# The first block of input weights, split in two halves, with its products ordered high part first

**Profiler page.** The page is one execution under the profiler, slowest core; times in us unless marked ns, Lnnn a source line. Parts: engine busy times, 40 slices in busy tenths (PEclk is TensorE's granted clock), DMA queues, the critical chain, the costliest instruction groups (busy, mean ns, idle before and its releaser), DMA issues.

```text
span 1672.0 us, 27426 instructions
## 1 busy us (share of the span) xinstructions
PE 1590.9 (95%) x10756; PEld 1472.2 (88%) x10756; DVE 779.8 (47%) x1682; ACT 464.9 (28%) x948; POOL 415.9 (25%) x388
## 2 busy tenths in 40 slices
PE   6999999999999998789999999999999999999984
PEld 6986799999996665578789999999999999999983
DVE  2008599999816652454554313223133231332347
ACT  3336523212226562253252111111111111111013
POOL 3520155222200001115394112221122211222004
PEclk8999999999999998999999999999999999999997
DMA  5220231133216107024202111101111011110002
GB/s 168 59 60 15 64 99 56 52 95 98 70 48 232 34 20 228 27 78 159 76 1 76 51 51 51 52 26 51 52 51 51 27 51 51 51 51 26 26 1 104
DMA packets 116781, 110.38 MB, mean 66 GB/s; under 512 B 15906, under 2 KB 101542, under 8 KB 116658
## 3 DMA queue, kind: packets, MB, share of 16 engines
q1 hardware_dynamic: 116658, 108.61, 20.7%
HBM read 88.61 MB, written 19.95 MB: 65 GB/s over the span
## 4 chain that ended last, share of the span: by engine, by line
PE 52%; DVE 2%; issue 1%; ACT 0%; DVEq 0%
PE bank L1623 30%; PE bank L1601 15%; PE bank L1404 6%; DVE y_tm L1835 1%; DVE stats L1810 1%; PE bank L1544 0%; DVE y_tm L1838 0%; PE bank L1767 0%; DVE y_acc L1609 0%; PE bank L1031 0%; PE bank L1000 0%; PE bank L1038 0%; ACT y_tm L1785 0%; DVE moments L1816 0%; DVE moments L1827 0%
## 5 line engine op out<-in xcount | busy, mean ns | idle before, releaser
L1623 PE MATMUL bank<-x_split,gate_up_split 128*128 128x352 f32 x3168 | 510.8, 323 | 2.8 <-issue 1.5
L1623 PEld LDWEIGHTS bank<-x_split,gate_up_split 128*128 128x128 f32 x3168 | 507.3, 188 | 3.7 <-issue 2.1
L2082 PE MATMUL bank<-w_split,xT_split 128*128 128x256 f32 (+1 forms) x2160 | 273.8, 285 | 8.4 <-POOL w_split L2288 8.0
L2082 PEld LDWEIGHTS bank<-w_split,xT_split 128*128 128x128 f32 (+1 forms) x2160 | 258.9, 181 | 14.5 <-issue 9.1
L1601 PE MATMUL bank<-hidden_split,weight_split 128*128 128x352 f32 x1584 | 258.6, 324 | 9.0 <-DVE y_acc L1609 6.9
L1601 PEld LDWEIGHTS bank<-hidden_split,weight_split 128*128 128x128 f32 x1584 | 255.6, 189 | 10.2 <-DVE y_acc L1609 7.8
L1694 DVE TENSOR_TENSOR hidden<-silu,bank 128x352 f32<-128x352 f32 x66 | 34.4, 522 | 413.0 <-ACT silu L1664 412.9
L1729 POOL TENSOR_TENSOR gate_up_split<-gate_up,gate_up_split 128x2048 fp32r<-128x2048 f32 x22 | 104.3, 4739 | 379.0 <-ACT gate_up_split L1656 379.0
L1609 DVE TENSOR_TENSOR y_acc<-y_acc,bank 128x352 f32<-128x352 f32 x264 | 137.3, 521 | 108.9 <-PE bank L1601 107.6
L2380 DVE TENSOR_SCALAR_CACHE_REDUCE chosen<-scores,level 128x384 uint8<-128x384 f32 (+2 forms) x198 | 174.3, 942 | 1.2
L2140 PE MATMUL bank<-xT_split,w_split 128*128 128x352 f32 x864 | 138.8, 323 | 1.2 <-ACT feature_stage L2253 1.2
(11 more groups left out here) (256 smaller groups left out, 1586.0 us busy)
## 6 DMA issues: line engine op xcount, KB each, us to landing
w_unit<-in_w_in_dram SPq DMA_DIRECT2D x16, 1024.0 KB, 5.6
gate_up<-in_w_gate_dram SPq DMA_DIRECT2D x22, 512.0 KB, 4.0
gate_up<-in_w_up_dram SPq DMA_DIRECT2D x22, 512.0 KB, 5.3
down_weight<-in_w_down_dram SPq DMA_DIRECT2D x11, 1024.0 KB, 4.9
scratch_dram<-feature_stage SPq DMA_DIRECT2D x36, 176.0 KB, 1.9
scores<-in_x_prompt_dram SPq DMA_DIRECT2D x8, 512.0 KB, 5.2
out_dram<-stage SPq DMA_DIRECT2D x32, 128.0 KB, 1.7
out_weight<-in_w_out_dram SPq DMA_DIRECT2D x16, 256.0 KB, 6.4
```

The source lines that it names most:

```text
L1623: mm = pe.matmul(PS[2 * c + w][:, 0:CH], gs[u][:, a, w, k, :], xs[:, b, k, c * CH:(c + 1) * CH], start=(k == 0 and (a, b) == PARTS[0]), st ...
L2082: mm = pe.matmul(bank[0:rows(i), 0:HALF], xs1[:, a, k, tile_cols(i)], w[:, b, k, :], start=(k == 0 and (a, b) == PARTS[0]), stop=(k == KD ...
```

**Starting point.**

| | before |
|---|---|
| time, median of 3 runs (lowest to highest) | 1681.45 us (1681.18 to 1682.91) |
| the profiled execution's own time | 1674.11 us |
| its span in the profile | 1672.0 us |
| PE busy | 1590.9 us (95%) |
| DVE, ACT, POOL busy | 779.8, 464.9, 415.9 us |
| mean granted clock of PE | 0.983 |
| the 48 matmuls of the first two token tiles | 8.08 us, from 18.27 us on |
| one split of a weight unit: ACT high part, POOL low part | 1.91 us, 4.49 us (first unit) |

**Computes.**

```python
z = jnp.einsum('btd,de->bte', x, w_in).astype(jnp.float32)
mq, mk, mv, mo, mi, mf, aq, ak, av, iq, ik, iw = jnp.split(z, split_points, axis=-1)
...
x = layer_norm(ALPHA * x + mix @ w_out, ln1_g, ln1_b)
ff = (jax.nn.silu(x @ w_gate) * (x @ w_up)) @ w_down
return layer_norm(ALPHA * x + ff, ln2_g, ln2_b)
```

**Modification.** For the first unit alone (n == 0), ACT writes the high part in two instructions, k 0 to 3 and then k 4 to 7. DVE, after the remainders of the first three token tiles, computes the low part of k 0 to 3; POOL computes that of k 4 to 7. TensorE runs the 24 matmuls of a token tile of this unit with all those that read the high part of the weights first (16), and then those that read the low part (8); it waits for each half of each part by itself. A new semaphore, `w_first`, counts the first half's two parts. SyncE waits for it too before it loads the second unit into the same raw buffer. The other 15 units keep their order and their splitting.

```diff
--- before.py
+++ after.py
@@ -181,6 +181,7 @@
         x_in = [sem(f"x_in{s}") for s in range(3)]
         x_low = sem("x_low")
         w_in_s, w_hi, w_lo = sem("w_in"), sem("w_hi"), sem("w_lo")
+        w_first = sem("w_first")
         wsm_in, wsm_hi, wsm_lo = sem("wsm_in"), sem("wsm_hi"), sem("wsm_lo")
         fstored = [sem(f"fstored{s}") for s in range(FST)]
         kix_in, gates_in = sem("kix_in"), sem("gates_in")
@@ -1950,6 +1951,8 @@
 
                 if n:
                     sp.wait_ge(w_lo, n)
+                if n == 1:
+                    sp.wait_ge(w_first, 2)
                 if n == 4:
 
                     sp.wait_ge(filled, pos[idx_jobs[-1]] + 1)
@@ -2073,15 +2076,20 @@
                         pe.wait_ge(freed, pos["ikf", 2] + 1)
                         mm = pe.transpose(bank[0:rows(i), 0:NSM], kiT[0:NSM, tile_cols(i)], ident[0:NSM, 0:NSM])
                     else:
-                        pe.wait_ge(w_lo, unit_no[g, u] + 1)
                         w = wsplit[unit_no[g, u] % 2]
-
+                        terms = [(k, a, b) for k in range(KD) for a, b in PARTS]
                         pe.wait_ge(x_low, 2 * i + 2)
-                        for k in range(KD):
-                            for a, b in PARTS:
-                                mm = pe.matmul(bank[0:rows(i), 0:HALF], xs1[:, a, k, tile_cols(i)], w[:, b, k, :],
-                                               start=(k == 0 and (a, b) == PARTS[0]),
-                                               stop=(k == KD - 1 and (a, b) == PARTS[-1]))
+                        if unit_no[g, u] == 0:
+
+                            terms.sort(key=lambda term: (term[2], term[0]))
+                        else:
+                            pe.wait_ge(w_lo, unit_no[g, u] + 1)
+                        for k, a, b in terms:
+                            if unit_no[g, u] == 0 and a == 0 and k in (0, 4):
+
+                                pe.wait_ge(*(((w_first, 1), (w_hi, 1)), ((w_first, 2), (w_lo, 1)))[b][k // 4])
+                            mm = pe.matmul(bank[0:rows(i), 0:HALF], xs1[:, a, k, tile_cols(i)], w[:, b, k, :],
+                                           start=((k, a, b) == terms[0]), stop=((k, a, b) == terms[-1]))
                 elif kind == "ikf":
                     _, c = job
                     pe.wait_ge(wsm_lo, 1)
@@ -2151,7 +2159,10 @@
                 act.wait_ge(w_in_s, 16 * (n + 1))
                 if n >= 2:
                     act.wait_ge(filled, unit_end[n - 2] + 1)
-                act.activation(wsplit[n % 2][:, 0], wraw[n >= 4], ACT.Copy).then_inc(w_hi, 1)
+                if n == 0:
+                    act.activation(wsplit[0][:, 0, 0:4], wraw[0][:, 0:4], ACT.Copy).then_inc(w_first, 1)
+                k = slice(0 if n else 4, KD)
+                act.activation(wsplit[n % 2][:, 0, k], wraw[n >= 4][:, k], ACT.Copy).then_inc(w_hi, 1)
 
 
             high_before = {6: [0], pos["tm", "iq", 0, 6]: [1]}
@@ -2284,8 +2295,9 @@
             def low(n):
 
                 pool.wait_ge(w_hi, n + 1)
-                hi, lo = wsplit[n % 2][:, 0], wsplit[n % 2][:, 1]
-                pool.tensor_tensor(lo, wraw[n >= 4], hi.bitcast(F32), ALU.subtract).then_inc(w_lo, 1)
+                k = slice(0 if n else 4, KD)
+                hi, lo = wsplit[n % 2][:, 0, k], wsplit[n % 2][:, 1, k]
+                pool.tensor_tensor(lo, wraw[n >= 4][:, k], hi.bitcast(F32), ALU.subtract).then_inc(w_lo, 1)
 
             low(0)
             pool.memset(gates, 0.0).then_inc(zeroed, 1)
@@ -2316,6 +2328,10 @@
 
             for n in range(2 * TILES):
                 i, j = divmod(n, 2)
+                if n == 6:
+                    dve.wait_ge(w_first, 1)
+                    dve.tensor_tensor(wsplit[0][:, 1, 0:4], wraw[0][:, 0:4], wsplit[0][:, 0, 0:4].bitcast(F32), ALU.subtract)\
+                        .then_inc(w_first, 1)
                 job_no = pos["xT", i, j]
                 dve.wait_ge(freed, job_no + 1)
                 hi, lo = (xs1[:, s, 4 * j:4 * j + 4, tile_cols(i)] for s in range(2))
```

**Effect.** Change in run time: -0.46%.

The changed kernel takes 1672.27 us (median of 8 runs, 1670.47 to 1679.71); the kernel before took 1681.32 us in as many runs beside it (1679.09 to 1684.61). The ratio is 0.9954, with a 95% interval of 0.9937 to 0.9972: faster by 0.28 to 0.63%, or 4.7 to 10.6 us.

The account below looks back on a forecast made before the run. The prediction took everything to wait for TensorE, idle 8.00 us until the first weight unit's low part was done. Between gains of 5.6 and about 6.8 us it took 6.1 us off 1681.45 us: 1675.3 us, range 1673.0 to 1678.4 us.

Parts of the forecast that it names:

- The start: First unit's first matmul: needs only half the high part, so PE starts at about 12.7 instead of 18.27 us, 5.6 us earlier.
- The other pieces come in time: First unit: later halves ready at about 13.6, 13.9 and 16.0 us; PE waits under 1 us for the last, if at all.
- The clock: First unit's matmuls: after only 2.4 us idle the clock may stay up, gaining about 6.8 us, otherwise 5.6 us.
- Little eats it: Rest of the kernel: engines follow the same job list and PE waits for a DMA only at the first token load.
- The way to a slower kernel: Later PE waits, moved, fall under half clock at some 2.5 us each; four give about 1685 us; chance of slower 0.03.

Follow-up runs that it names:

- the second trace of the changed kernel: The changed kernel run once more with no edit, for another trace and more times: 1672.25 us (5 runs), ratio 0.9960 to the kernel before.

**Why the prediction was right on the outcome, and where it was off.**

The main cause is TensorE's earlier start on the first block of input weights. In the kernel before, TensorE sat idle for 8.0 us at the start, until GpSimd had finished the low part of the whole block at 18.0 us; in the changed kernel it waits 1.8 to 2.1 us, for half of the high part alone, and starts at 13.4 to 13.6 us. With the whole change kept but TensorE's first product held back to 18.8 us, the kernel took 1680.36 us, a ratio of 1.0003 (0.9988 to 1.0019) to the kernel before on the same chip (median 1677.92 us in 25 runs), where the change by itself took 1672.25 us, a ratio of 0.9960 (0.9946 to 0.9973).

- **The start, right in its size.** The prediction took the first product from 18.27 to about 12.7 us, 5.6 us earlier. Between the run held back and the second trace of the changed kernel it is 5.2 us (18.79 to 13.60 us), and the same two are 5.2 us apart when the fourth token tile is turned (26.13 and 20.89 us). Its clock time, 12.7 us, was off by 0.7 to 0.9 us: the row that it came from has ScalarE starting on the weights at 11.52 us, and in the traces of the changed kernel that start is at 12.23 and 12.40 us. The profiled execution of before had its operands early: TensorE had turned the third token tile by 10.27 us in it, and by 11.59 and 11.52 us in the two traces of the changed kernel.
- **The other pieces come in time, right.** The prediction had the later halves of the weights ready before TensorE needs them, or less than 1 us late. No product of the first tile waited for a later piece; the second high half took 1.04 us, VectorE's remainder 1.23 us, GpSimd's 2.46 us (forecast 1.05 us, about 1.2 us, 2.25 us). All of the parts are needed for that, by one trace each: without the halves (the order alone) the tile waited 0.77 us for GpSimd, without the order 0.62 us for VectorE, and with both remainders on GpSimd 1.09 us for the second.
- **The clock, the step that missed.** The prediction allowed for a gain of about 6.8 us in place of 5.6 us, should a short wait leave TensorE's clock up, and took 6.1 us. The 6.8 us does not follow from its own figures: a first tile in 2.8 us instead of 5.3 us adds 2.5 us, which makes 8.1 us, or 7.1 us after the wait of 1 us for GpSimd. The clock did not stay up: in the second trace the granted clock is 0.50 (1.2 GHz) from 14.5 to 17.9 us, after an idle stretch of 2.1 us, and in the first the matmuls ran at half pace from 13.4 us to about 16.3 us. The gain at the start is the smaller figure, 5.2 to 5.7 us. A fall of the clock was priced at 2.5 us, somewhat high: with TensorE kept busy through the whole wait of the kernel before, it is 5.81 us from the first product to the turning of the fourth token tile, against 7.34 us held back and 7.91 us in the trace of before, 1.5 to 2.1 us less.
- **Little eats it, borne out by the times, on too narrow a reason.** The prediction took the lead of the start to last to the end, as the engines follow the same list of jobs and TensorE waits for a DMA in one place only. There is a second place, by way of ScalarE: its copies of the index keys stand behind its splitting of the fourth weight block, and TensorE waits for them before it turns the index keys. Where that block's load took 5.4 us, in the trace of before, the wait was 1.4 us; in the two traces of the changed kernel the load took 6.8 and 6.6 us and the wait 3.0 us. Against the trace of before the lead shrinks by this wait, and by the half clock behind it, from 5.3 us at the fourth tile's turning (26.18 and 20.89 us) to 2.1 us at the second turn of the index keys (98.87 and 96.76 us, second trace). The earlier start is not the cause: held back, the kernel has the long load (6.7 us) and the wait (3.1 us) too, and the changed kernel's lead over it is 5.27 us at the first turn, at 92.2 and 97.5 us.
- **The time.** 1675.3 us was forecast (1673.0 to 1678.4); the median is 1672.27 us, 0.7 us under the range, beside runs of before whose median is 1681.32 us. By the ratio of 0.9954 the 1681.45 us of before become 1673.7 us, in the range. The gain in that series is 9.0 us by the medians and 4.7 to 10.6 us by the interval; in the second series it is 5.7 us by the medians (1677.92 and 1672.25 us) and 0.27 to 0.54% by the interval. The 5.2 to 5.7 us that the traces show at the start are 0.31 to 0.34% of 1681 us and lie in the interval of both. Why the first series gave more by the medians stays open. The traces show no further gain that is the change's: the second trace of the changed kernel leads the kernel held back by 5.2 us up to 356 us and by 8.1 us at the output projection (752.77 and 760.90 us), but the first trace, of the same program, stands at 758.18 us there, 5.4 us behind the second and only 2.7 us ahead of the kernel held back. That the median landed within 3.1 us of the forecast is in part luck, as single executions spread over more than the gain.
- **The way to a slower kernel** was that later waits of TensorE, moved by a few us, fall under half clock; four such falls, at 2.5 us each, were to make it slower than before. The changed kernel's first trace shows such a fall, a granted clock of 0.50 from 92.0 to 97.4 us, which the trace of before lacks; but the run held back, whose products start as late as before, has a fall at the same place in its work (0.53 from 97.4 to 101.0 us), so the earlier start is not needed for it.

Two pages of the Trainium skill bear on the division of the remainder. "GPSIMD Engine Reference", section "Elementwise — side-by-side cycle accounting", gives VectorE about half of GpSimd's time for a float32 addition of two tensors (2293 and 4497 ns for 2048 elements a partition); the trace agrees for a subtraction, with 1.23 against 2.46 us for halves of 1024 elements and 4.49 us for the whole block on GpSimd. "SBUF — State Buffer", section "SBUF: two separate sides", says that a VectorE operation with two SBUF inputs and a GpSimd one that reads SBUF shut each other out of a shared port; here the two overlap for only 0.23 us (14.32 to 14.55 us), and GpSimd's half took 2.46 us beside VectorE and 2.39 and 2.35 us without it, so no more than about 0.1 us of this is to be seen here.

**What to carry to other kernels.**

At the start of a kernel, where the busiest engine waits for data to be prepared, let its first work need only the first piece: split the preparation, give the slow part to two engines, and order the work so that what is ready first is used first. In one trace each, leaving out any one of the three brought back a wait of 0.6 to 1.1 us; the times (ratios of 0.9974 to 0.9981, against 0.9960 with all three) point the same way, but their intervals overlap. Before a gain of a few us is read from two traces, a kernel that undoes only the suspected step is the better partner than the trace of before, whose execution may have been a lucky one.

**What the runs showed that was not expected.**

The granted clock of the profile read 1.00 in stretches at the start where the matmuls ran at half pace: 16 of them took 3.76 us with the order alone, where 24 took 3.10 us a little later, both at a shown 1.00. In these traces the first entry of the granted clock stands behind such a stretch, at 23.0 us with the order alone and at 16.3 us in the first trace of the changed kernel, and ahead of it the view shows 1.00. At the start of a trace the pace of equal matmuls is the safer clock.

Executions of one kernel on one chip spread over 11 us (before: 1672.31 to 1683.26 us in 25 runs). Three places where they part are these. The wait for ScalarE before the first turn of the index keys is 1.4 us in the trace of before, 1.3 us with both remainders on GpSimd and 2.7 to 3.2 us in the six other traces: the load of the fourth weight block that it hangs on took 5.4 and 5.3 us in those two, 6.6 to 6.8 us in five of the six, and 5.4 us in the sixth, where it was issued later. A wait of 1.2 us for ScalarE near 450 us is missing in the second trace of the changed kernel and in that with both remainders on GpSimd, and stands in the six others. The third is the half clock between 690 and 731 us.
